# Where a norm's row factor is applied: to the inputs of the projections, or by GpSimd to their results

## The chip, the cores and the metric

One core of a Trainium2 chip. The time is device microseconds of one execution of the program, from three runs of the kernel. TensorE (PE) multiplies, VectorE (DVE), ScalarE (ACT) and GpSimd (POOL) compute on tiles, and SyncE (SP) issues the large transfers.

## What is computed

Two decoder layers on 256 positions of width 2048, all in float32:

```
for layer in range(2):
    h = rms_norm(x, attn_norm_g[layer])            # x * rsqrt(mean(x*x) + eps) * g
    if layer == 0:
        p = h @ even_w_in                          # 6304 columns
        mix = concat(diff_attention(...), rwkv7(...)) @ even_w_out
    else:
        p = h @ odd_w_in                           # 8192 columns
        mix = hgrn2(p, ...) @ odd_w_out
    x = x + mix
    h = rms_norm(x, ffn_norm_g[layer])
    x = x + (silu(h @ w_gate) * (h @ w_up)) @ w_down
return rms_norm(x, final_norm_g)
```

The row factor rsqrt(mean(x*x) + eps) is one number for each position. It can stand in front of a projection or behind it: (f * x * g) @ w = f * ((x * g) @ w).

## The kernel before

Everything lies transposed: features on the 128 partitions, the 256 positions along the free axis. x is 16 slices (k = 0 to 15) of 128 x 256. A **block** is 128 output columns of a projection: 1 MB of weights, 16 tiles of 128 x 128 (12 in the last down pass of an FFN). SP loads it (L280, four buffers). ScalarE rounds it into a high part, half a block at a time (L287), VectorE makes the rest into a low part (L292). TensorE multiplies, for each tile, the high weights with the high and low part of the activations (L322, 512 columns) and the low weights with the high part (L327, 256 columns). Two blocks of high and low parts and two accumulators in PSUM alternate. The result is evacuated by VectorE (L343), which adds the two halves of an accumulator. Each engine works through its own list of instructions in order, and waits on semaphores; the order of the interleaving is written out by hand.

The order of blocks is: two low-rank blocks and 48 even blocks (6 for each of 8 steps), 16 output blocks, FFN 0 in three passes (16, 16 and 12 hidden blocks, gate and up in turn, then 16 down blocks), 64 odd blocks (4 for each of 16 heads), 16 output blocks, FFN 1.

**Norm** (`norm` on ACT, DVE and PE; m = 0 to 4). While the residual blocks in front of it are added up (`square`, L962 and L964), VectorE squares each slice (L969) and adds it to a sum (`add_square`, L694). Then TensorE sums over the partitions with a matrix of ones (L1133), ScalarE makes the factor with Ln and Exp (L451, L453), and for each of 16 slices VectorE makes x * g * factor (L705), ScalarE its high part (L456) and VectorE its low part (L708). TensorE multiplies slice by slice as they come, for the first two blocks at once (L304, L305). Norm 0 has its squares made by ScalarE (L462) and summed in a tree by VectorE. Norm 4 is the output's (L701).

**Even step** (`even_step`; j = 0 to 7). The six results of a step go to r3 (r, k, v) and aqk, av (q, k and v of the attention). They are evacuated by VectorE during the step in front, at places in its list named `evacuate(0)` to `evacuate(4)`, and the last, `evacuate(-1)`, in the step itself. `low(n)` are the low parts of coming blocks. `dense(n)` on TensorE multiplies the next n tiles of the coming step's blocks between the mixer's own matmuls. GpSimd multiplies q and k with a cosine table (L428), and makes six masked copies X of a matrix (L433), one for each level of an inversion. On TensorE, level l is `z(l)` (L1220, waits for X l and for VectorE), then `txt(l)` (L1228, L1229); z(1) also waits for the KTR products of VectorE (L856). VectorE's list around the change, with the lines of the profile: L844, L847, L850, L853, L856, `low(6)`, the attention's mask and row maxima (L872 to L877), `evacuate(1)`, `low(7)`, `level(1)` (L863), `low(8)`.

x shares its memory with the tiles of the even steps, so it is loaded a second time after them, by GpSimd (L443), and VectorE waits for that before the output blocks.

**Odd step** (`odd_step`; h = 0 to 15). hf, hi, hg and hq are evacuated by VectorE, hq in its own step and the others in the step in front. ScalarE makes sigmoids of hf and hg (`gates`, L631, L632) and a logarithm (L639), VectorE a running sum and differences (L1050, L1030, L1032), ScalarE exponentials, VectorE products (L1042), which TensorE waits for (L1380, L1384).

**FFN** (`ffn`). Gate is evacuated to gate32, ScalarE makes Silu of it (L619), up is evacuated to hid32, VectorE multiplies both (L998) and splits the product (L1000, L1002).

Of the kernel before, what the change touches and what calls it, by code (L numbers as in the profile page):

```python
# [13 lines left out]
P = 128  # L14
D = 2048
T = 256
# [69 lines left out]
def build(nc, xT, w_even, w_even_out, w_odd, w_odd_out, w_gu, w_down, consts, gains, par, par_ln, wa_up, g_up, out):  # L86
    with ExitStack() as ctx:
# [17 lines left out]
        ARENA = 17100  # L105
        arena = sb("arena", [P, ARENA])
        x = arena[:, 0:KT * T].rearrange("p (k t) -> p k t", t=T)
# [65 lines left out]
        used[0] = KT * T  # L173
# [16 lines left out]
        used[0] = KT * T  # L190
        sil = take(2, T)
        gate32 = take(2, T)
        hid32 = take(2, T)
        nsq = take(4, T)
        nss = take(T)
        nrs = take(T)
        n32 = take(2, T)
        lamv = take(2, 64)
        sq_all = take(KT, T)
# [43 lines left out]
        for group in (  # L243
            "consts_in x_in x_back credits sq sq_sum sq_total norm_ln norm_rstd h32 h_high h_low out_done",
            "lam_dve lam_act",
            "low_zero low_diff low_mixed low_acts",
            "hid_silu hid_prod hid_high hid_done base_mask",
            "rw_par rw_late rw_d rw_xr rw_xk rw_xv rw_za rw_sig rw_a rw_lw rw_b rw_mid rw_e1 rw_e2 rw_ebm rw_scl rw_omka rw_sq rw_kk",
            "rw_ss rw_ssmax rw_ssln rw_rn rw_kkn rw_t1 rw_k2 rw_at rw_kka rw_bt rw_kt rw_rt rw_rk rw_bonus rw_bv rw_vt rw_vn",
# [129 lines left out]
        def _(sp):  # L379
            sp.dma_start(x, xT).then_inc(S["x_in"], 16)  # L380
            sp.dma_start(gn[:], gains).then_inc(S["consts_in"], 16)
            sp.dma_start(cst[:], consts).then_inc(S["consts_in"], 16)
            for n in range(LOWRANK, EVEN + 6):
                Block(n).load(sp, w_even[n])
# [30 lines left out]
            for q in range(4):  # L415
                sp.wait_ge(S["h32"], 4 * KT + 4 * q + 4)
                sp.dma_start(out[:, 4 * q:4 * q + 4], x[:, 4 * q:4 * q + 4]).then_inc(S["out_done"], 16)
            sp.wait_ge(S["out_done"], 64)


        @block.gpsimd
        def _(pool):
            def even_step(j):

                evacuated(pool, EVEN + 6 * j + 4)
                pool.wait_ge(S["at_end"], j + 1)
                for c in range(2):
                    pool.tensor_tensor(qk[:, c], aqk[:, c], cst[:, C_COS:C_COS + T], ALU.mult).then_inc(S["at_cos"], 1)  # L428
                pool.wait_ge(S["rw_LTR"], 2 * j + 2)
                for l in range(1, LEVELS):  # L430

                    pool.wait_ge(S["rw_Z"], 6 * j + max(l - 2, 0))
                    pool.tensor_tensor(Xb[:, l % 2], LTR[:, :, 0:P], bc(level_mask(l), 4), ALU.mult).then_inc(S["rw_X"], 1)  # L433

            pool.wait_ge(S["consts_in"], 32)
# [4 lines left out]
            even_step(7)  # L440
# [6 lines left out]
        def _(act):  # L447
            def norm(m):
# [11 lines left out]
            act.wait_ge(S["x_in"], 16)  # L460
# [4 lines left out]
            for n in range(2):  # L465
                for half in range(2):
                    Block(LOWRANK + n).high(act, half)
            norm(0)

            act.dma_start(wa, wa_up[0]).then_inc(S["rw_par"], 16)  # L470
            act.dma_start(pj, par[0]).then_inc(S["rw_par"], 16)
            act.dma_start(gu[0:32], g_up[0]).then_inc(S["rw_late"], 16)
            act.dma_start(pln, par_ln[0]).then_inc(S["rw_late"], 16)
            for n in range(2):
                for half in range(2):
                    Block(LOWRANK + n + 2).high(act, half)
# [119 lines left out]
            def square(base, before_norm=False):  # L596

                if before_norm:
                    act.preload_act_table_set("natural_log_exp_and_others")
                at_end = base + KT == TOTAL  # L600
                with act.Fori(0, KT // 4 - at_end) as i:
                    for u in range(4):
                        for half in range(2):
                            Block(base + 2 + u, i, 4).high(act, half)
                for n in range(TOTAL - 2, TOTAL if at_end else 0):
                    for half in range(2):
                        Block(n).high(act, half)

            def ffn(layer):
                norm(1 + 2 * layer)  # L610
                first = 0
                for m, (gate_up, down) in zip(PASSES, FFN[layer]):
                    with act.Fori(0, m // 2) as i:
                        for b in range(2):
# [3 lines left out]
                            Block(gate_up + 2 * b, i, 4).wait_evacuated(act)  # L618
# [4 lines left out]
                    square(down, before_norm=first == FB)  # L623

            square(EVEN_OUT, before_norm=True)
            ffn(0)
# [7 lines left out]
            def odd_step(h, last=False):  # L634
# [33 lines left out]
                if not last:  # L668
                    blocks[4].high(act, 1)
                    evacuated(act, ODD + 4 * h + 6)  # L670
# [7 lines left out]
            evacuated(act, ODD + 2)  # L678
# [4 lines left out]
            square(ODD_OUT, before_norm=True)  # L683
            ffn(1)
# [4 lines left out]
        def _(dve):  # L689
            def add_square(m, k, u):  # L690

                dve.wait_ge(S["sq"], m * KT + k + 1)
                dve.wait_ge(S["sq_sum"], m * (KT + 1) + k + 1)
                dve.tensor_tensor(nss, nss, nsq[:, u], ALU.add).then_inc(S["sq_sum"], 1)  # L694

            def norm(m, gain):
# [767 lines left out]
```

## Time and profile before

| what | value |
|---|---|
| median of 3 runs (2817.59 to 2819.71) | 2817.7 us |
| the profiled execution, time | 2817.83 us |
| the profiled execution, span from first to last instruction | 2816.0 us |
| mean granted clock of TensorE | 0.974 |
| TensorE, VectorE, ScalarE, GpSimd busy | 94%, 70%, 44%, 3% |

A row of the timeline has the start in us, the duration in us (of a whole group where xN stands at its end), the engine, the line of the kernel, the operation, out<-in with the shape, and in brackets how long the engine had been idle before it and what ended that. "x8" at the end means eight instructions merged. Spans on GpSimd are rough.

### The profile page before, as it was taken

To read this page: it belongs to the slowest core of one execution; us is meant where nothing else is said; L and a number is where in the kernel's file an instruction comes from. 1 tells how busy PE (TensorE), PEld (TensorE's weight loads), DVE (VectorE), ACT (ScalarE), POOL (GpSimd) and SP (SyncE) were. 2 spreads that over 40 slices of the span, in tenths; PEclk is the share of its full clock that TensorE was granted. 3 is DMA by queue.
4 is the path that set the end of the run, shared out by engine and by line. 5 is a ranking of instruction groups with operands and counts; after the bars stand their busy time and mean duration, and the time that the engine had idled before them with its cause. 6 is when DMAs were issued, how large, how long until landed. Compare 5 with 4: busy or idle time off the path is not lost.

```text
span 2816.0 us, 44576 instructions
## 1 busy us (share of the span) xinstructions
PE 2654.5 (94%) x15618; PEld 2330.9 (83%) x15618; DVE 1980.4 (70%) x3168; ACT 1242.2 (44%) x1639; POOL 79.1 (3%) x69
## 2 busy tenths in 40 slices
PE   6999999969899999999998999997989999999998
PEld 5888787858788888888887898896878888888887
DVE  6677777755766566656688999997776656655668
ACT  4444344423455334433445655653355434433443
POOL 0111111110000000000000000000000000000000
PEclk9999999988999999999999999998999999999999
DMA  5322222204455555555554444443545555555543
GB/s 220 104 92 92 92 91 92 92 31 163 151 186 188 180 191 182 191 179 188 180 168 165 156 168 152 159 169 105 188 156 184 188 182 192 181 179 192 187 157 134
DMA packets 65259, 439.53 MB, mean 156 GB/s; under 512 B 9377, under 2 KB 10785, under 8 KB 15393
## 3 DMA queue, kind: packets, MB, share of 16 engines
q1 hardware_dynamic: 61200, 435.70, 44.2%
q0 software_dynamic: 144, 2.10, 0.2%
q10 hardware_dynamic: 3840, 0.70, 0.1%
q8 instruction: 52, 0.85, 0.1%
q14 instruction: 23, 0.18, 0.0%
HBM read 436.37 MB, written 2.10 MB: 156 GB/s over the span
## 4 chain that ended last, share of the span: by engine, by line
PE 87%; DVE 9%; issue 2%; ACT 1%; DMA 0%; DVEq 0%; ACTq 0%
PE acc L322 51%; PE acc L327 26%; PE mixer_banks L1220 2%; PE mixer_banks L1384 2%; PE mixer_banks L1229 2%; PE mixer_banks L1228 1%; DVE w_low L292 1%; DVE arena L705 1%; DVE arena L343 1%; DVE h_split L708 1%; PE mixer_banks L1144 1%; DVE arena L856 0%; DVE arena L863 0%; DVE arena L844 0%; PE acc L304 0%
## 5 line engine op out<-in xcount | busy, mean ns | idle before, releaser
L287 ACT ACTIVATE w_high<-w_raw 128x1024 fp32r<-128x1024 f32 x836 | 884.7, 1060 | 1155.3 <-PE acc L327 1143.9
L292 DVE TENSOR_TENSOR w_low<-w_raw,w_high 128x1024 fp32r<-128x1024 f32 x836 | 1021.7, 1223 | 403.7 <-ACT w_high L287 392.7
L322 PE MATMUL acc<-h_split,w_high 128*128 128x512 f32 x4512 | 1184.5, 400 | 9.6 <-DVE arena L343 6.5
L322 PEld LDWEIGHTS acc<-h_split,w_high 128*128 128x128 f32 x4512 | 809.3, 190 | 158.9 <-issue 17.1
L327 PEld LDWEIGHTS acc<-h_split,w_low 128*128 128x128 f32 x4512 | 635.0, 191 | 55.8
L327 PE MATMUL acc<-h_split,w_low 128*128 128x256 f32 x4512 | 652.0, 282 | 0.0
L322 PE MATMUL acc<-mix_split,w_high 128*128 128x512 f32 x1920 | 490.7, 396 | 20.3 <-DVE mix_split L1002 15.9
L322 PEld LDWEIGHTS acc<-mix_split,w_high 128*128 128x128 f32 x1920 | 347.5, 191 | 84.2 <-issue 22.3
L327 PEld LDWEIGHTS acc<-mix_split,w_low 128*128 128x128 f32 x1920 | 267.0, 192 | 20.9
L327 PE MATMUL acc<-mix_split,w_low 128*128 128x256 f32 x1920 | 272.7, 284 | 0.0
L343 DVE TENSOR_REDUCE arena<-acc 128x256 f32<-128x512 f32 x290 | 199.7, 689 | 82.5 <-PE acc L327 82.4
L962 DVE TENSOR_TENSOR arena<-arena,acc 128x256 f32 (+1 forms) x128 | 53.7, 420 | 60.0 <-PE acc L327 60.0
L527 ACT ACTIVATE arena<-mixer_banks 128x512 f32<-128x512 f32 x48 | 28.7, 599 | 123.4 <-PE mixer_banks L1220 123.2
L863 DVE TENSOR_TENSOR arena<-arena,mixer_banks 128x1024 f32<-128x1024 f32 x40 | 48.8, 1221 | 48.7 <-PE mixer_banks L1229 48.7
L1220 PE MATMUL mixer_banks<-arena 128*128 128x128 f32 x384 | 54.2, 285 | 26.1 <-DVE arena L856 18.1
L1229 PE MATMUL mixer_banks<-arena 128*128 128x128 f32 x384 | 73.5, 285 | 0.3 <-ACT arena L527 0.3
L1220 PEld LDWEIGHTS mixer_banks<-arena 128*128 128x128 f32 x384 | 48.2, 196 | 30.3 <-DVE arena L856 13.9
L1228 PE MATMUL mixer_banks<-arena 128*128 128x128 f32 x320 | 66.1, 290 | 3.2 <-ACT arena L527 3.2
L433 POOL TENSOR_TENSOR arena<-arena,constants_sb 128x512 f32<-128x512 f32 x48 | 58.8, 1232 | 301.1 <-DVE arena L844 153.8
L304 PE MATMUL acc<-h_split,w_high 128*128 128x512 f32 x128 | 54.2, 456 | 13.9 <-DVE h_split L708 13.9
L1229 PEld LDWEIGHTS mixer_banks<-arena 128*128 128x128 f32 x384 | 59.8, 202 | 0.4 <-ACT arena L527 0.4
L964 DVE TENSOR_TENSOR arena<-arena,acc 128x256 f32 (+1 forms) x128 | 53.8, 421 | 4.4
(235 smaller groups left out, 1675.6 us busy)
## 6 DMA issues: line engine op xcount, KB each, us to landing
w_raw<-w_gu SPq DMA_DIRECT2D x176, 1024.0 KB, 4.7
w_raw<-w_down SPq DMA_DIRECT2D x64, 1024.0 KB, 4.9
w_raw<-w_odd SPq DMA_DIRECT2D x64, 1024.0 KB, 4.7
w_raw<-w_even SPq DMA_DIRECT2D x50, 1024.0 KB, 4.8
w_raw<-w_down SPq DMA_DIRECT2D x32, 768.0 KB, 4.2
w_raw<-w_even_out SPq DMA_DIRECT2D x16, 1024.0 KB, 4.7
w_raw<-w_odd_out SPq DMA_DIRECT2D x16, 1024.0 KB, 4.7
arena<-xT SPq DMA_DIRECT2D x1, 2048.0 KB, 7.8
```

The costliest lines, as they stand in the source:

```text
L287: act.activation(wh[:, self.res, ks], raw[:, self.raw, ks], ACT.Copy).then_inc(high_done, 1)
L292: dve.tensor_tensor(wl[:, self.res, ks], raw[:, self.raw, ks], wh[:, self.res, ks].bitcast(F32), ALU.subtract).then_inc(low_done, 1)
L304: pe.matmul(acc[self.acc][:, 0:2 * T], wh[:, self.res, k], flat(split[:, k]), start=k == 0, stop=stop)
L322: pe.matmul(acc[self.acc][:, 0:2 * T], wh[:, self.res, k], flat(split[:, k]), start=k == 0, stop=k == self.kt - 1)
L327: last = pe.matmul(acc[self.acc][:, 0:T], wl[:, self.res, k], split[:, k, 0], start=False, stop=k == self.kt - 1, skip_group_check=True)
L343: dve.reduce_sum(dst, acc[self.acc].rearrange("p (s t) -> p t s", s=2), AX.X).then_inc(evac_done, 1)
L433: pool.tensor_tensor(Xb[:, l % 2], LTR[:, :, 0:P], bc(level_mask(l), 4), ALU.mult).then_inc(S["rw_X"], 1)
L964: dve.tensor_tensor(x[:, k], x[:, k], b, ALU.add).then_inc(evac_done, 1)
L1220: last = pe.matmul(bank(2)[:, n * P:(n + 1) * P], Xb[:, l % 2, n], TT[:, n, 0], start=True, stop=True)
L1228: pe.matmul(o[:, 0:P], TT[:, n, 1], Zs[:, n], start=True, stop=True)
L1229: last = pe.matmul(o[:, P:2 * P], Zs[:, n], TT[:, n, 1], start=True, stop=True)
L1384: prod = pe.matmul(pm[:, l * T + c * P:l * T + (c + 1) * P], XX[:, l or 7, cols], XX[:, l, cols], start=True, stop=True)
```

## The change

The inputs of the projections are split without the factor. As soon as a slice of x is final, ScalarE makes the high part of x * g (`high_part`) and VectorE the low part (`low_part`). TensorE runs the first block after a norm slice by slice, then half of the second, then the matmul with ones, then the rest of the second. GpSimd multiplies each result of a projection by the factor after VectorE has evacuated it (`scale`), which in the FFN is done to gate before Silu and to Silu's result after it. Whoever read an evacuated result waits for GpSimd's count (`even_scaled`, `hg_scaled`, `gate_scaled`, `hid_scaled`) in place of the evacuation. The squares for the sums are made by ScalarE and added by GpSimd (`add_squares`). x and the factor have memory of their own, so the second load goes away. At the start x comes in four parts around the first weights, and the matrix of ones is set by VectorE. Several semaphores are merged under new names, without another order of the work.

```
         @block.gpsimd
         def _(pool):
-            def even_step(j):
-                evacuated(pool, EVEN + 6 * j + 4)
+            def scale(n, dst, done):
+                evacuated(pool, n)
+                pool.tensor_tensor(dst, dst, nrs, ALU.mult).then_inc(S[done], 1)
+            def add_squares(m, rounds):
+                pool.memset(nss, 0.0).then_inc(S["sq_sum"], 1)
+                with pool.Fori(0, rounds) as i:
+                    for u in range(4):
...
+                        pool.tensor_tensor(nss, nss, nsq[:, u], ALU.add).then_inc(S["sq_sum"], 1)
+            def even_step(j, more=True):
+                def scale_next(u):
+                    if more or u < 0:
+                        scale(EVEN + 6 * j + 6 + u, even_dst[u], "even_scaled")
+                scale_next(-1)
+                pool.wait_ge(S["even_scaled"], 6 * j + 7)
                 pool.wait_ge(S["at_end"], j + 1)
                 for c in range(2):
                     pool.tensor_tensor(qk[:, c], aqk[:, c], cst[:, C_COS:C_COS + T], ALU.mult).then_inc(S["at_cos"], 1)
+                scale_next(0)
+                scale_next(1)
                 pool.wait_ge(S["rw_LTR"], 2 * j + 2)
                 for l in range(1, LEVELS):
                     pool.wait_ge(S["rw_Z"], 6 * j + max(l - 2, 0))
                     pool.tensor_tensor(Xb[:, l % 2], LTR[:, :, 0:P], bc(level_mask(l), 4), ALU.mult).then_inc(S["rw_X"], 1)
+                    if l == 4:
+                        scale_next(2)
+                scale_next(3)
+                scale_next(4)
+            def ffn(layer):
+                pool.wait_ge(S["norm_rstd"], 2 + 2 * layer)
...
+                            scale(Block(gate_up + 2 * b, i, 4).n, gate32[:, b], "gate_scaled")
+                            pool.wait_ge(S["hid_silu"], first + 2 * i + b + 1)
+                            pool.tensor_tensor(sil[:, b], sil[:, b], nrs, ALU.mult).then_inc(S["hid_scaled"], 1)
...
+                add_squares(2 + 2 * layer, KT // 4)
...
-            pool.dma_start(x, xT).then_inc(S["x_back"], 16)
...
+            with pool.Fori(0, NHG - 1) as h:
+                for u, dst in enumerate((hq, hf, hi, hg)):
+                    scale(Block(ODD + 3 + u, h, 4).n, dst, "hg_scaled")
...
         @block.scalar
...
-                for k in range(KT if m < 4 else 0):
-                    act.wait_ge(S["h32"], m * KT + k + 1)
-                    act.activation(hh[:, k], n32[:, k % 2], ACT.Copy).then_inc(S["h_high"], 1)
+            def high_part(k, gain):
+                act.activation(hh[:, k], x[:, k], ACT.Copy, scale=gain).then_inc(S["h_high"], 1)
...
+            for half in range(2):
+                Block(LOWRANK).high(act, half)
+            for q in range(4):
+                act.wait_ge(S[f"x_in{q}"], 16)
+                for k in range(4 * q, 4 * q + 4):
+                    high_part(k, gn[:, G_ATT0 + k:G_ATT0 + k + 1])
+            for half in range(2):
+                Block(LOWRANK + 1).high(act, half)
             for q in range(4):
                 act.activation(sq_all[:, 4 * q:4 * q + 4], x[:, 4 * q:4 * q + 4], ACT.Square).then_inc(S["sq"], 4)
...
+                for k in range(KT):                                   # square(base, norm, gain)
+                    for half in range(2 if base + k + 2 < TOTAL else 0):
+                        Block(base + k + 2).high(act, half)
+                    Block(base + k).wait_evacuated(act)
+                    if gain is not None:
+                        high_part(k, gn[:, gain + k:gain + k + 1])
+                    act.wait_ge(S["sq_sum"], norm * (KT + 1) + k - 2)
+                    act.activation(nsq[:, k % 4], x[:, k], ACT.Square).then_inc(S["sq"], 1)
...
         @block.vector
...
+            def low_part(k, gain):
+                dve.scalar_tensor_tensor(hl[:, k], x[:, k], gain, hh[:, k].bitcast(F32), ALU.mult, ALU.subtract).then_inc(S["h_low"], 1)
...
-                        dve.tensor_tensor(nsq[:, u], x[:, k], x[:, k], ALU.mult).then_inc(S["sq"], 1)
-                        add_square(norm, k, u)
+                    if gain is not None:
+                        dve.wait_ge(S["h_high"], norm * KT + k + 1)
+                        low_part(k, ...)
...
         @block.tensor
             def norm(m):
+                first = (LOWRANK, FFN[0][0][0], ODD, FFN[1][0][0], None)[m]
+                if m < 4:
+                    for k in range(KT):
+                        pe.wait_ge(S["h_low"], m * KT + k + 1)
+                        Block(first).tile(pe, k, hs)
+                    Block(first + 1).products(pe, 0, hs)
                 pe.wait_ge(S["sq_sum"], (m + 1) * (KT + 1))
                 pe.matmul(bank(0)[:, 0:T], ones, nss, start=True, stop=True).then_inc(S["sq_total"], 1)
                 if m < 4:
-                    for k in range(KT):
-                        pe.wait_ge(S["h_low"], m * KT + k + 1)
-                        Block(first).tile(pe, k, hs, (1, 2))
-                        Block(first + 1).tile(pe, k, hs, (0, 1))
+                    Block(first + 1).products(pe, 1, hs)
```

## Rows read from the trace of the kernel before

**Rows 1.** The page's busy times: engine, us, share, instructions.

```profile
PE 2654.5 (94%) x15618; PEld 2330.9 (83%) x15618; DVE 1980.4 (70%) x3168; ACT 1242.2 (44%) x1639; POOL 79.1 (3%) x69
```

**Rows 2.** Timeline of TensorE around norms 1, 2 and 3.

```profile
739.91 1.22 PE L1133 MATMUL mixer_banks<-arena,constants_sb 128*128 128x256 f32 x2 [3.29 <-DVE arena L694]
...
759.99 2.09 PE L322 MATMUL acc<-h_split,w_high 128*128 128x512 f32 x8 [2.65 <-DVE arena L343]
...
1500.72 1.22 PE L1133 MATMUL mixer_banks<-arena,constants_sb 128*128 128x256 f32 x2 [3.82 <-DVE arena L694]
...
1519.45 2.08 PE L322 MATMUL acc<-h_split,w_high 128*128 128x512 f32 x8 [1.11 <-DVE arena L343]
...
1522.32 2.00 PE L322 MATMUL acc<-h_split,w_high 128*128 128x512 f32 x8
...
1525.12 2.00 PE L322 MATMUL acc<-h_split,w_high 128*128 128x512 f32 x8
...
2044.92 0.70 PE L1133 MATMUL mixer_banks<-arena,constants_sb 128*128 128x256 f32 x2 [3.29 <-DVE arena L694]
...
2064.48 2.08 PE L322 MATMUL acc<-h_split,w_high 128*128 128x512 f32 x8 [2.78 <-DVE arena L343]
```

**Rows 3.** Timeline of ScalarE, norm 1: Exp, later table load.

```profile
741.67 0.42 ACT L453 ACTIVATE arena<-arena 128x256 f32<-128x256 f32 x1
...
755.63 1.28 ACT L287 ACT_TABLE_LOAD   x1
```

**Rows 4.** Timeline of the start: squares, TensorE's sum, first ordinary block.

```profile
8.65 3.89 ACT L462 ACTIVATE arena<-arena 128x1024 f32<-128x1024 f32 x4 [5.99 <-DMA arena<-xT]
...
17.74 1.19 PE L1133 MATMUL mixer_banks<-arena,constants_sb 128*128 128x256 f32 x2 [17.74 <-DVE arena L725]
...
42.10 3.61 PE L322 MATMUL acc<-h_split,w_high 128*128 128x512 f32 x8 [2.99 <-ACT w_high L287]
```

**Rows 5.** Timeline of VectorE before the output blocks of layer 0.

```profile
652.80 0.27 DVE L975 MEMSET arena<- 128x256 f32 x1 [8.59 <-DMA arena<-xT]
```

**Rows 6.** Timeline of TensorE in an even step.

```profile
151.75 0.70 PE L1177 MATMUL mixer_banks<-arena,constants_sb 128*128 128x256 f32 x2 [1.91 <-ACT arena L500]
...
170.69 1.16 PE L1220 MATMUL mixer_banks<-arena 128*128 128x128 f32 x8 [2.12 <-DVE arena L856]
```

**Rows 7.** Timeline of VectorE, same step: `evacuate(1)`, `low(7)`.

```profile
173.87 0.69 DVE L343 TENSOR_REDUCE arena<-acc 128x256 f32<-128x512 f32 x1
174.48 1.22 DVE L292 TENSOR_TENSOR w_low<-w_raw,w_high 128x1024 fp32r<-128x1024 f32 x1
```

**Rows 8.** Timeline of GpSimd: two cosine products, a masked copy.

```profile
72.71 2.41 POOL L428 TENSOR_TENSOR arena<-arena,constants_sb 128x256 f32<-128x256 f32 x2 [72.25 <-DVE arena L343]
...
171.93 1.09 POOL L433 TENSOR_TENSOR arena<-arena,constants_sb 128x512 f32<-128x512 f32 x1 [3.58 <-PE mixer_banks L1220]
```

**Rows 9.** Timeline of VectorE beside GpSimd's copies at 165.76 to 168.35.

```profile
166.26 1.13 DVE L850 TENSOR_TENSOR arena<-arena,constants_sb 128x512 f32<-128x512 f32 x1
167.43 2.00 DVE L853 TENSOR_TENSOR arena<-constants_sb,arena 128x1024 f32<-128x1024 f32 x1
```

**Rows 10.** Timeline: the prep chain's last product, TensorE's first use.

```profile
159.79 0.43 DVE L828 TENSOR_TENSOR arena<-arena 128x256 f32<-128x256 f32 x1
...
161.27 1.14 PE L1188 MATMUL mixer_banks<-arena 64*128 64x256 f32 x8
```

**Rows 11.** Timeline of VectorE and TensorE in an odd step.

```profile
1717.11 0.68 DVE L343 TENSOR_REDUCE arena<-acc 128x256 f32<-128x512 f32 x1
...
1724.67 1.29 DVE L1042 TENSOR_TENSOR arena<-arena 128x128 f32<-128x128 f32 x6
...
1726.48 0.39 PE L1380 MATMUL mixer_banks<-arena 128*128 128x128 f32 x2
```

**Rows 12.** Timeline of VectorE in the FFN's loop.

```profile
1059.25 0.69 DVE L343 TENSOR_REDUCE arena<-acc 128x256 f32<-128x512 f32 x1 [0.47 <-PE acc L327]
...
1065.65 0.43 DVE L998 TENSOR_TENSOR arena<-arena 128x256 f32<-128x256 f32 x1
```

More of the change, by code:

```diff
@@ L594, in _, with square, ffn @@
             even_step(7, even_block(7), more=False)
-            def square(base, before_norm=False):
-                if before_norm:
-                    act.preload_act_table_set("natural_log_exp_and_others")
+            def square(base, norm=None, gain=None):
                 at_end = base + KT == TOTAL
[L601 to L609, printed above, removed]
+                if norm is None:
+                    with act.Fori(0, KT // 4) as i:
+                        for u in range(4):
+                            for half in range(2):
+                                Block(base + 2 + u, i, 4).high(act, half)
+                    return
+                act.preload_act_table_set("natural_log_exp_and_others")
+                for k in range(KT):
[6 more added lines that the diff above has]
+                    act.activation(nsq[:, k % 4], x[:, k], ACT.Square).then_inc(S["sq"], 1)
+            def ffn(layer, gain):
                 norm(1 + 2 * layer)
@@ L622, in ffn @@
                     first += m
-                    square(down, before_norm=first == FB)
-            square(EVEN_OUT, before_norm=True)
-            ffn(0)
+                    square(down, 2 + 2 * layer if first == FB else None, gain)
+            square(EVEN_OUT, 1, G_FFN0)
+            ffn(0, G_ATT1)
             norm(2)
@@ L715, in _ @@
             dve.memset(c_ln08, math.log(1.0 - LAM_INIT))
+            dve.memset(ones, 1.0)
             dve.memset(c_shift, LOG_SHIFT / 2 * math.log(2.0)).then_inc(S["credits"], 1)
+            dve.wait_ge(S["gains_in"], 16)
+            for half in range(2):
+                Block(LOWRANK).low(dve, half)
+            for k in range(KT):
+                dve.wait_ge(S["h_high"], k + 1)
+                low_part(k, gn[:, G_ATT0 + k:G_ATT0 + k + 1])
+            for half in range(2):
+                Block(LOWRANK + 1).low(dve, half)
             dve.wait_ge(S["sq"], KT)
@@ L954, in _, with square @@
             added = [0]
-            def square(base, kt=KT, norm=None):
+            def square(base, kt=KT, norm=None, gain=None):
                 def one(k, u, this, ahead):
@@ L1122, in _ @@
             odd_step(NHG - 1, last=True)
-            square(ODD_OUT, norm=3)
-            ffn(1, G_FFN1)
-            norm(4, G_FIN)
+            square(ODD_OUT, norm=3, gain=G_FFN1)
+            ffn(1, None)
+            dve.wait_ge(S["norm_rstd"], 5)
+            for k in range(KT):
+                dve.scalar_tensor_tensor(x[:, k], x[:, k], gn[:, G_FIN + k:G_FIN + k + 1], nrs, ALU.mult, ALU.mult).then_inc(S["h32"], 1)
         @block.tensor
```

215 lines of the change are left out of this document (109 added, 106 removed).

## The prediction

> **What bounds the kernel now.** I read the page's busy shares first: TensorE is busy 94% of the span and GpSimd almost never [rows 1], so an edit pays where TensorE waits and costs where it makes TensorE wait. Next I read the instruction timeline of TensorE around the four norms, where it stands still or runs slowly. Then I read an even step and an odd step on all engines, because there GpSimd gets new work and the question is who waits for it. One size serves throughout: a dense half block (8 weight tiles, high and low part) takes 2.80 us (1522.32 to 1525.12), so two blocks take 11.2 us [rows 2]. In both kinds of step dense work and mixer work are interleaved by hand on TensorE.
>
> **Norms 1 to 3: what goes.** A norm's stretch runs from the end of the last product in front of it (the start of the L1133 matmul less its idle time) to the restart of ordinary block products. It is 736.62 to 759.99, 1496.90 to 1519.45 and 2041.63 to 2064.48, that is 23.4, 22.6 and 22.9 us [rows 2]. Each holds two blocks, 11.2 us of work, so 12.2, 11.4 and 11.7 us are lost, 35.2 together. They go to the square and sum of the last block, the factor, and a tile rate set by VectorE's and ScalarE's splitting.
>
> After the change the high and low parts of x times gain are made block by block beside the products in front. Count from t0, the end of the last product. Block 15 of x is evacuated, scaled and split some 3 us later, and TensorE wants it after 15 tiles, 5 us on, so the first block runs at full rate. After the first half of the second block (8.4 us) comes the ones-matmul. From its start to the end of the factor's Exp took 739.91 to 742.09, 2.2 us, of which the matmuls took 1.22; they took 0.70 in norm 3 [rows 2, 3], so I take 1.7. ScalarE is held in its queue meanwhile, with the high parts of the third block behind that wait. VectorE's low part, and behind it the evacuation of the first block, follow. From the table load to the restart this chain took 755.63 to 759.99, 4.4 us [rows 2, 3]. So the restart is at t0 + 14.5, 3.3 over the 11.2 us of work. In front of the odd stage no table load (1.28) stands there, which leaves 2.0. Kept: 3.3 + 2.0 + 3.3 = 8.6. Gained: **26.6 us**, bounds 20 (the first restarts are late by more GpSimd steps) to 30.
>
> **Norm 0.** Before, the first undisturbed block starts at 42.10 [rows 4]. After, ScalarE does in order: two high halves at about 1.0 from about 7 us (the first weights then stand behind 0.7 MB; the squares started when 2 MB of x had come, at 8.65), 16 high parts at about 0.4 (as the Exp of the same shape [rows 3]), two more halves, the squares in 3.9 [rows 4], as long apiece as a half. That is 21.3. The tree of sums took from 12.54 to the ones-matmul at 17.74, 5.2, and the matmuls 1.2 [rows 4], which gives 27.7. The second half of a block takes 2.8 to 5.6 (a cold start), so the next block starts at 31 to 33.5. Gained: **10 us**, bounds 6 to 13.
>
> **The reload of x.** VectorE waited 8.59 us for it before the first output block [rows 5], but TensorE had two blocks to multiply and loses nothing: 0, at best 1 gained.
>
> **Even steps: what is added.** GpSimd now works in this order: the last scale of the step, two cosine products, scale 0, scale 1, then the six masked copies X, with scale 2 after the fourth. Scale 1 waits until VectorE has evacuated that block. VectorE does this after the KTR products and the attention's row maxima. TensorE's z(1) waits for X 1, so X 1 now stands behind an evacuation that used to come after z(1). In the step at 145 to 215 us, z(1) starts at 170.69, after 2.12 us of idling for VectorE's KTR (L856) [rows 6]; the evacuation in question starts at 173.87 and ends at 174.56 [rows 7]. The order is the same in each of the first seven steps; the eighth has no next blocks.
>
> Prices on GpSimd: a 128x512 product takes 1.09, two 128x256 products took 2.41 with VectorE in between, so one takes about 0.7 with its neighbours aside [rows 8]. Who yields to whom: the 1024-column operation with two SBUF inputs at 167.43 took 2.00 beside such a GpSimd product, and the equally long one at 174.48 took 1.22 [rows 7, 9]. I read this as one blocking the other.
>
> With blocking: the low part at 174.48 ends at 175.70, the scale at 176.4, X 1 at 177.5, and z(1) starts at 177.6, which is 6.9 later. X 1 and X 2 no longer block VectorE at 166 to 169 (0.78 on the row above, and the operation of half the length in front of it, at 166.26, took 1.13 where half of 1.22 was due [rows 9]), which brings the evacuation forward by 1.2; the scale and the two cosine products now fall into VectorE's unbroken run before 160 and block it three times by 0.6. Net 7.4 us. Without any blocking it is 174.56 - 1.2 + 0.2 + 0.7 + 1.1 = 175.3, 4.6 later. TensorE has nothing else to do there: its next instruction is z(1), and everything behind it in its queue, dense tiles too, moves with it. After z(1) it ran without a wait to the end of the step, so nothing gives the time back. I take 7.4 because the 2.00 us row is of exactly such a pair: 7 x 7.4 = **52 us lost**, bounds 7 x 4.6 = 32 and 7 x 8.5 = 60 (a slower clock after 8 us of idling). TensorE's earlier wait, for the last of the prep chain (159.79 + 0.42, wanted at 161.27 [rows 10]), has 1 us of slack against 1.8 of blocking; that 0.8 is inside the 7.4. In the eighth step, where TensorE waits for this chain anyway, it costs 1.5 (0 to 3).
>
> The Trainium skill ("SBUF — State Buffer", section "SBUF: two separate sides") says that GpSimd and VectorE share one port pair, and that whoever starts first, a GpSimd operation or a VectorE one with two SBUF inputs, holds it for the whole instruction while the other fully blocks. It speaks against this change; by it the stall is the 7.4 us, and with a port shared evenly it would be the 4.6 us. The row of 2.00 us agrees with it.
>
> **Odd steps.** Four scales a head. VectorE's timeline of a head shows almost no pause. The scale of q follows its evacuation at 1717.11 and meets a run of small two-input products: VectorE loses 0.6 (0 to 0.7). The last of its products ends at 1725.96 and TensorE wants it at 1726.48 [rows 11], so 0.4 is free with the semaphore: 0.2 a head, **3 us** in 16 heads. If the scale of the gate also holds up ScalarE's sigmoids by 0.65, it is 0.85 a head, 14 in all; the lower bound is 0.
>
> **FFN.** Gate's evacuation at 1059.25 to the product with up at 1065.65 is 6.4 us [rows 12]. The new chain in it is the evacuation 0.7, a low part in the way 1.2, scale 0.7, Silu 0.4 (as the Exp), scale 0.7: 3.7. It costs 0 while that cover stands; were it exceeded, each microsecond would count 88 times. The last down pass has VectorE one square and one sum shorter and one split longer: 0.
>
> **The end.** The sum of the last square is made on GpSimd (0.7) instead of VectorE (0.43 for such a length [rows 12]), with one more hand-over: 0.4 lost (0 to 1).
>
> **Sum.** The profiled execution took 2817.83 us (span 2816.0), and the median of the runs is 2817.7, so no correction: 2817.8 - 26.6 - 10 + 52 + 1.5 + 3 + 0.4 = **2838.1 us**.
>
> **Rivals.** (1) *The stall is short or is given back.* Place: z(1). If the two engines do not block each other and ScalarE and VectorE, running ahead during the stall, save TensorE the 1.9 us that it waits for them early in a step (L1177 [rows 6]), a step costs 4.6 - 1.9 = 2.7, in all 19: 2817.8 - 36.6 + 19 + 0.4 = 2801. Faster by over 0.2% from under 4.4 us a step. For it: the timeline's ends on GpSimd are rough. Against it: the order of the queues, which no duration changes. With 4.6 and nothing back it is 2814, no change. (2) *VectorE becomes the bound of the odd steps*: 14 instead of 3, and the upper price of the stall, 2849 to 2860. For it: VectorE's lack of pauses there. (3) *The norms' gap stays*: the split is ready, but ScalarE's queue, now with squares, split and norm, holds up the third block longer; only 10 of 26.6 come, 2855. Against it: ScalarE needs 3 us of the 4.2 to 5.6 us of an output block.
>
> **How the numbers follow.** Forecast 0.52 (2825 to 2850); rival 1 0.17 for faster and 0.12 for no change; rival 2 0.12; rival 3 0.07. The range 2806 to 2860 reaches into rival 1 and takes in most of rivals 2 and 3. A measurement of this kernel tells about 0.2% from no change. Faster 0.17, same 0.13, slower 0.70.
>
> **What would show it.** Right: z(1) (L1220's first group) idle for about 8 to 10 us in seven steps with a GpSimd product as releaser, and in the eighth not; norm stretches of 14.5, 13.2 and 14.5 us; VectorE's two-input operations lengthened beside GpSimd's. Wrong: z(1) starting within 2 us of VectorE's last KTR product, a wait inside the FFN loop, or odd steps longer by over 0.9 us each.

## The result, and the profile after

The changed kernel takes 2852.0 us (median of 4 runs, 2843.8 to 2853.0) beside 2817.6 us before: a ratio of 1.0116, 95% interval 1.0101 to 1.0131. The forecast was 2838.1 us with a range of 2806 to 2860. The direction and the main mechanism were right; the time is 14 us above the forecast.

Two executions of the changed kernel were profiled, of 2843.8 and of 2852.1 us. The second one stands at the median and is used here unless the text says otherwise. Busy times, and the chain that ended last (the work that set the end of the program, followed back from its last instruction), from its page (busy times before: [rows 1]):

```profile
PE 2667.1 (94%) x15618; PEld 2340.9 (82%) x15618; DVE 1973.5 (69%) x2973; ACT 1270.7 (45%) x1703; POOL 450.2 (16%) x426
...
PE 78%; issue 14%; POOL 3%; DVE 3%; ACT 1%; DMA 0%; POOLq 0%; DVEq 0%; ACTq 0%; SPq 0%
```

The same chain before:

```profile
PE 87%; DVE 9%; issue 2%; ACT 1%; DMA 0%; DVEq 0%; ACTq 0%
```

TensorE, VectorE and ScalarE are about as busy as before, and GpSimd is still busy for only 16%. What is new is that GpSimd has a share (3%) of the chain that ended last. (Issue is time for which the page names no releaser; why its share grew is not known.) The stages show where the time went. The table takes the starts of the same TensorE instructions in both traces and gives the difference of each stretch, after minus before, in us. The last down pass of an FFN is counted with what follows it, the norm or the end:

| stretch | predicted | measured |
| --- | --- | --- |
| start to the first even step | -10 | -9.6 |
| seven even steps | +52 | +58.1 |
| eighth even step | +1.5 | +4.35 |
| norms 1, 2, 3 with the blocks in front of them | -26.6 (-8.9, -9.4, -8.4 before rounding) | -9.2, -8.2, -8.4 |
| FFN passes | 0 | +4.7 |
| odd steps | +3 | +3.55 |
| end | +0.4 | -0.9 |
| sum | +20.3 | +34.3 |

**The even step.** TensorE's timeline in the step from 381.9 to 463.4 us: the score products, then z(1); and z(1) of the eighth step:

```profile
404.91 0.50 PE L1269 MATMUL mixer_banks<-arena 64*128 64x128 f32 x4 [1.67 <-DVE arena L909]
...
414.75 2.07 PE L1280 MATMUL mixer_banks<-arena 128*128 128x128 f32 x8 [7.66 <-POOL arena L465]
...
645.93 2.05 PE L1280 MATMUL mixer_banks<-arena 128*128 128x128 f32 x8 [3.44 <-DVE arena L918]
```

z(1) waits 7.66 us, and its releaser is GpSimd's masked copy X (L465), where it was VectorE's KTR product with 2.12 us [rows 6]. In the seven steps with next blocks the idle time is 6.0 to 7.7 us, each with GpSimd as releaser; in the eighth it is VectorE again. The score products of the kernel before, in the step of [rows 6]:

```profile
166.40 0.50 PE L1209 MATMUL mixer_banks<-arena 64*128 64x128 f32 x4 [1.31 <-DVE arena L847]
```

From them to z(1) it took 170.69 - 166.40 = 4.29 us before, and it takes 414.75 - 404.91 = 9.84 us now. The idle time varies with the modelled end of the matmul in front; this distance does not. GpSimd and VectorE in the same step, first the preparation chain, then the stall:

```profile
392.42 1.65 POOL L438 TENSOR_TENSOR arena<-arena,norm_scale 128x256 f32<-128x256 f32 x1 [9.42 <-DVE arena L345]
394.02 1.79 POOL L458 TENSOR_TENSOR arena<-arena,constants_sb 128x256 f32<-128x256 f32 x2
...
411.93 1.55 POOL L438 TENSOR_TENSOR arena<-arena,norm_scale 128x256 f32<-128x256 f32 x1 [8.34 <-DVE arena L345]
413.44 2.13 POOL L465 TENSOR_TENSOR arena<-arena,constants_sb 128x512 f32<-128x512 f32 x2
```

```profile
393.38 0.96 DVE L873 TENSOR_TENSOR arena<-arena 128x256 f32<-128x256 f32 x1
394.27 0.95 DVE L875 TENSOR_TENSOR arena<-arena 128x256 f32<-128x256 f32 x1
395.14 0.95 DVE L879 TENSOR_TENSOR arena<-arena 128x256 f32<-128x256 f32 x1
396.13 0.42 DVE L881 SCALAR_TENSOR_TENSOR arena<-arena 128x256 f32<-128x256 f32 x1
...
411.16 0.69 DVE L345 TENSOR_REDUCE arena<-acc 128x256 f32<-128x512 f32 x1
411.77 1.22 DVE L294 TENSOR_TENSOR w_low<-w_raw,w_high 128x1024 fp32r<-128x1024 f32 x1
```

Read the stall from the end: VectorE evacuates block 1 at 411.16, GpSimd's scale of it starts at 411.93 and lasts until 413.48 beside VectorE's low part, X 1 follows, and z(1) starts at 414.75. In the preparation chain (VectorE's unbroken run of products ahead of the score products) three VectorE products of 256 columns take 0.95 us where the next one takes 0.42: one for each of GpSimd's three products (a scale and two cosines).

**Norm 1.** TensorE, ScalarE and VectorE from the first tile of the first block to the restart (before: [rows 2, 3]):

```profile
789.22 0.40 PE L306 MATMUL acc<-h_split,w_high 128*128 128x512 f32 x1
...
797.68 0.60 PE L1199 MATMUL mixer_banks<-arena,constants_sb 128*128 128x256 f32 x2
...
803.62 2.67 PE L324 MATMUL acc<-h_split,w_high 128*128 128x512 f32 x8 [2.55 <-DVE arena L345]
...
798.83 0.42 ACT L517 ACTIVATE norm_scale<-norm_scale 128x256 f32<-128x256 f32 x1
799.26 1.28 ACT L289 ACT_TABLE_LOAD   x1
800.56 2.00 ACT L289 ACTIVATE w_high<-w_raw 128x1024 fp32r<-128x1024 f32 x2
...
801.65 1.23 DVE L294 TENSOR_TENSOR w_low<-w_raw,w_high 128x1024 fp32r<-128x1024 f32 x1 [8.97 <-ACT w_high L289]
802.79 0.69 DVE L345 TENSOR_REDUCE arena<-acc 128x256 f32<-128x512 f32 x1
```

The stretch is 803.62 - 789.22 = 14.4 us, where it was 23.4. Behind the factor's Exp stand, in ScalarE's queue, a table load and the third block's high parts, then VectorE's low part and the evacuation for which TensorE waits 2.55 us.

### The profile page after: what moved, and what is told of

It is laid out like the page before. It is cut to its first block, busy times and chain, and to the rows that moved or that the text cites. A ratio compares the mean times of both kernels' runs of the same rounds, so it can differ in the third digit from the quotient of the medians.

```text
span 2842.0 us, 45329 instructions
## 1 busy us (share of the span) xinstructions
PE 2657.1 (93%) x15618; PEld 2333.0 (82%) x15618; DVE 1973.2 (69%) x2973; ACT 1270.3 (45%) x1703; POOL 439.7 (15%) x426
## 4 chain that ended last, share of the span: by engine, by line
PE 78%; issue 14%; DVE 3%; POOL 3%; ACT 1%; DMA 0%; POOLq 0%; DVEq 0%; SPq 0%; ACTq 0%
PE acc L324 48%; PE acc L329 25%; PE mixer_banks L1446 2%; POOL arena L465 1%; POOL arena L438 1%; PE mixer_banks L1280 1%; PE mixer_banks L1289 1%; PE mixer_banks L1288 1%; PE acc L306 0%; POOL arena L458 0%; DVE arena L345 0%; PE mixer_banks L1204 0%; DVE w_low L294 0%; DVE arena L925 0%; DMA w_raw<-w_even 0%
## 5 line engine op out<-in xcount | busy, mean ns | idle before, releaser
L294 DVE TENSOR_TENSOR w_low<-w_raw,w_high 128x1024 fp32r<-128x1024 f32 x836 | 1055.3, 1263 | 434.1 <-ACT w_high L289 424.3
L324 PE MATMUL acc<-h_split,w_high 128*128 128x512 f32 x4576 | 1203.1, 400 | 9.6 <-DVE arena L345 9.6
L324 PEld LDWEIGHTS acc<-h_split,w_high 128*128 128x128 f32 x4576 | 821.5, 191 | 162.1 <-issue 15.8
L329 PEld LDWEIGHTS acc<-h_split,w_low 128*128 128x128 f32 x4576 | 646.9, 191 | 57.1
L329 PE MATMUL acc<-h_split,w_low 128*128 128x256 f32 x4576 | 664.0, 283 | 0.0
L438 POOL TENSOR_TENSOR arena<-arena,norm_scale 128x256 f32<-128x256 f32 x202 | 216.9, 1074 | 1907.0 <-DVE arena L345 1905.8
L925 DVE TENSOR_TENSOR arena<-arena,mixer_banks 128x1024 f32<-128x1024 f32 x40 | 48.8, 1221 | 95.9 <-PE mixer_banks L1289 95.9
L1280 PEld LDWEIGHTS mixer_banks<-arena 128*128 128x128 f32 x384 | 53.2, 214 | 61.9 <-issue 54.8
L447 POOL TENSOR_TENSOR arena<-arena 128x256 f32<-128x256 f32 x64 | 60.3, 942 | 280.7 <-ACT arena L684 280.7
L480 POOL TENSOR_TENSOR arena<-arena,norm_scale 128x256 f32<-128x256 f32 x88 | 93.7, 1065 | 58.3 <-ACT arena L696 58.3
L1025 DVE TENSOR_TENSOR x_residual<-x_residual,acc 128x256 f32 (+1 forms) x128 | 53.6, 419 | 59.7 <-PE acc L329 59.7
L465 POOL TENSOR_TENSOR arena<-arena,constants_sb 128x512 f32<-128x512 f32 x48 | 54.0, 1132 | 98.7 <-PE mixer_banks L1280 92.2
```

The lines of the kernel that those rows point to most:

```text
L294: dve.tensor_tensor(wl[:, self.res, ks], raw[:, self.raw, ks], wh[:, self.res, ks].bitcast(F32), ALU.subtract).then_inc(low_done, 1)
L324: pe.matmul(acc[self.acc][:, 0:2 * T], wh[:, self.res, k], flat(split[:, k]), start=k == 0, stop=k == self.kt - 1)
L329: last = pe.matmul(acc[self.acc][:, 0:T], wl[:, self.res, k], split[:, k, 0], start=False, stop=k == self.kt - 1, skip_group_check=True)
L438: pool.tensor_tensor(dst, dst, nrs, ALU.mult).then_inc(S[done], 1)
L447: pool.tensor_tensor(nss, nss, nsq[:, u], ALU.add).then_inc(S["sq_sum"], 1)
L480: pool.tensor_tensor(sil[:, b], sil[:, b], nrs, ALU.mult).then_inc(S["hid_scaled"], 1)
```

## The experiments

Times are medians beside runs of the kernel before on the same chip (2818.0 us in the first four, 2818.1 us in the last three).

**1. Only the order of GpSimd's queue undone** (`x_first`):

```diff
                 for c in range(2):
                     pool.tensor_tensor(qk[:, c], aqk[:, c], ...)
-                scale_next(0)
-                scale_next(1)
                 pool.wait_ge(S["rw_LTR"], 2 * j + 2)
                 for l in range(1, LEVELS):
...
+                    if l == 2:
+                        scale_next(0)
+                        scale_next(1)
```

> The changed kernel with one thing moved: in each even step GpSimd issues X 1 and X 2 ahead of the scales of the next step's blocks 0 and 1, not behind them; all products stay. Queue-order theory: z(1) waits for VectorE's KTR products again (idle near 2 us), about 6.6 us a step come back in seven steps, and 0.8 a step stays for GpSimd's products blocking VectorE in the preparation chain: 2852 - 46 = 2806 us (2798 to 2815). Port theory (the stall is VectorE being blocked by the added products, wherever they stand): at most 15 us come back, 2837 us or more, and z(1) stays idle for over 5 us.

Measured: 2801.0 us, ratio to before 0.9942 (0.9929 to 0.9955), so 51 us came back by moving two lines: more than the stall's 38.6 us. In the profiled execution, the slowest of the five (2808.3 us), the seven steps are 46.9 us shorter than in the changed kernel: 38.6 from the score products to z(1), and 8.3 behind, where the matmuls are fast again (z(1) itself 1.16 us for 2.07). TensorE's timeline, score products and z(1):

```profile
376.82 0.50 PE L1270 MATMUL mixer_banks<-arena 64*128 64x128 f32 x4 [1.67 <-DVE arena L910]
...
381.11 1.16 PE L1281 MATMUL mixer_banks<-arena 128*128 128x128 f32 x8 [2.09 <-DVE arena L919]
```

z(1) follows the score products after 4.29 us, as it did before, with VectorE as releaser and 2.1 us of idling; in the changed kernel it was 9.84. Every added product is still there, so the stall was the order of the queue; that the added products block VectorE wherever they stand does not explain it. What does not come back is the start of the score products: 23.04 us behind the start of the step, as in the changed kernel (23.03) and against 21.09 before.

**2. Only the order, without a product** (`before_x_waits`), the kernel before with one wait:

```diff
+                if more:
+                    evacuated(pool, EVEN + 6 * j + 7)
                 pool.wait_ge(S["rw_LTR"], 2 * j + 2)
```

> The kernel before with a wait alone: in seven even steps GpSimd waits for VectorE's evacuation of the next step's block 1 before it makes X 1; no product is added. Queue-order theory: z(1) comes 3.9 to 5.1 us later, idle 6 to 7 us, 7 x 4.6 = 32 us lost: 2850 us (2845 to 2860 with slower matmuls after the pause). Port theory: without added products nothing is lost, 2818 to 2823 us.

Measured: 2855.7 us, ratio 1.0131 (1.0117 to 1.0146), 38 us lost. Score products and z(1):

```profile
400.86 0.50 PE L1211 MATMUL mixer_banks<-arena 64*128 64x128 f32 x4
...
410.10 2.07 PE L1222 MATMUL mixer_banks<-arena 128*128 128x128 f32 x8 [7.07 <-POOL arena L435]
```

The distance is 9.24 us instead of 4.29: 4.95 us by the wait alone. In the changed kernel it is 5.55. In both kernels the evacuation starts 6.25 us behind the score products (407.11 here, 411.16 there), so X 1 and X 2 have left VectorE's way in both, and the other 0.6 go to the scale that stands between the evacuation and X. The wait is most of the stall, from both sides.

**3. The preparation chain freed too** (`x_and_cos_first`), on top of experiment 1:

```diff
-                scale_next(-1)
                 pool.wait_ge(S["even_scaled"], 6 * j + 7)
...
                     if l == 2:
+                        scale_next(-1)
                         scale_next(0)
                         scale_next(1)
```

> As x_first, and the scale of the attention value (the last scale of the step) also moved behind X 2, so that GpSimd's two cosine products come ahead of it and nothing of the added work lies in VectorE's preparation chain. If that chain loses 0.8 us a step to GpSimd's products, as the prediction's term has it: 6 us less than x_first, near 2800. If its 1 us of slack covers them, the same time as x_first within 2 us, and the idle time ahead of the score products (1.7 us in the changed kernel, 1.3 before) does not change.

Measured: 2796.1 us, ratio 0.9922 (0.9909 to 0.9934), 4.9 us below experiment 1; the runs of the two (2791.7 to 2800.7 and 2799.9 to 2808.3) just touch. The traces show it more plainly: the score products start 21.96 us into the step, 1.08 earlier (9.6 us in seven steps), and TensorE idles 1.31 us ahead of them instead of 1.67:

```profile
373.61 0.50 PE L1270 MATMUL mixer_banks<-arena 64*128 64x128 f32 x4 [1.31 <-DVE arena L910]
...
363.69 0.42 DVE L874 TENSOR_TENSOR arena<-arena 128x256 f32<-128x256 f32 x1
364.03 0.42 DVE L876 TENSOR_TENSOR arena<-arena 128x256 f32<-128x256 f32 x1
364.37 0.42 DVE L880 TENSOR_TENSOR arena<-arena 128x256 f32<-128x256 f32 x1
```

The three products are at 0.42 us again: it was GpSimd beside them that held them. There was no slack that covered this. The 0.9 us that are left against before show in VectorE's list at the step's start, where the cosine products now fall:

```profile
352.93 1.42 POOL L457 TENSOR_TENSOR arena<-arena,constants_sb 128x256 f32<-128x256 f32 x2 [0.16 <-POOL arena L438]
...
353.67 0.82 DVE L1001 TENSOR_SCALAR mix_split<-arena 128x256 f32 x1 [0.16 <-DVE arena L999]
...
355.20 0.15 DVE L842 TENSOR_SCALAR small<-arena 128x1 f32<-128x1 f32 x1
355.59 0.96 DVE L843 TENSOR_TENSOR arena<-arena 128x768 f32<-128x768 f32 x1 [0.23 <-issue]
```

VectorE's rounding takes 0.82 instead of 0.30 us beside the cosines. L843 starts 0.39 us behind L842, where the same pair was 0.07 apart before (362.20 and 362.27): a pause for which the trace names no releaser. That is 0.52 + 0.32 = 0.84 of the 0.9; the pause is in the changed kernel too (384.89 and 385.28). No run took these two away, so this part is read from the rows. TensorE also waits 0.47 us at the start of the step for GpSimd's last scale, but it does so in the changed kernel as well, and there its next wait ends 6.51 us into the step, as before.

**4. The changed kernel again** (`after_again`), unaltered:

> The changed kernel unaltered, beside the others on the same chip, to have its even step, norms and clock in a second trace. Expected 2852 us; the profiled execution shown (2844) was 8 us quicker than its sister runs. If the 8 us are TensorE's granted clock, this trace has the same idle times and longer matmuls in a few places; if they are a stall, one idle time is longer.

Measured: 2852.2 us. It shows where the profile of 2843.8 us was quicker: the stretch from z(1) of the eighth step to the output blocks took 51.5 us here and 44.9 there; before took 48.8. Busy times by stretch (PE, PEld, DVE, ACT, POOL, then PEclk, the granted clock; here, then the quicker one, then before):

```profile
645.93:697.44 51.51, 37.00 (x197) 31.92 (x198) 16.03 (x32) 12.64 (x33) 4.67 (x5) 0.70 0.00 0
```

```profile
644.25:689.14 44.89, 28.93 (x197) 25.16 (x198) 16.02 (x32) 12.65 (x33) 4.88 (x5) 0.92 0.00 0
```

```profile
595.83:644.58 48.75, 34.03 (x198) 29.35 (x198) 16.03 (x32) 12.64 (x33) 4.64 (x5) 0.78 0.00 0
```

The same matmuls are busy for 37.0, 28.9 and 34.0 us at 0.70, 0.92 and 0.78 of full clock, and the other engines' work is the same to 0.2 us. So 6.6 of the 8 us between the two profiles are the clock in this stretch, in which TensorE has no dense work to fill its pauses.

**5. The norm's remaining gap** (`third_block_first`), on top of experiment 3, on ScalarE:

```diff
+                for half in range(2):
+                    Block(FFN[layer][0][0] + 2).high(act, half)
                 norm(1 + 2 * layer)
...
+            for half in range(2):
+                Block(ODD + 2).high(act, half)
             norm(2)
```

(the same high halves are left out of the first turn of the loops behind)

> x_and_cos_first with one more move, on ScalarE: at norms 1 to 3 the high halves of the third block are made ahead of the factor's Ln and Exp, not behind them. The prediction's theory of the norm's stretch (14.5 us of which 11.2 are work, because the third block's high parts wait in ScalarE's queue behind the factor, and VectorE's low part and the evacuation behind them): the restart comes right behind the second half of the second block, 2.6 us earlier in norms 1 and 3 and 1.2 in norm 2, 6.4 us in all: 2796 - 6 = 2790 us (2785 to 2792, the lower end if the first matmuls behind the pause, 2.67 instead of 2.00 us, are quicker too). Rival (the factor itself is what is late, with GpSimd's scale of the first block behind it): no change, 2796.

Measured: 2786.4 us, ratio 0.9894 (0.9876 to 0.9913), 9.7 us below experiment 3 and 1.1% below the kernel before: the best version here. Norm 1, ScalarE and TensorE:

```profile
739.12 1.06 ACT L289 ACTIVATE w_high<-w_raw 128x1024 fp32r<-128x1024 f32 x1 [1.76 <-PE acc L307]
742.31 0.48 ACT L516 ACTIVATE norm_scale<-mixer_banks,small 128x256 f32<-128x256 f32 x1 [2.13 <-PE mixer_banks L1210]
...
741.92 2.20 PE L324 MATMUL acc<-h_split,w_high 128*128 128x512 f32 x8
743.95 1.11 PE L329 MATMUL acc<-h_split,w_low 128*128 128x256 f32 x8
744.90 2.00 PE L324 MATMUL acc<-h_split,w_high 128*128 128x512 f32 x8
```

The restart at 744.90 follows the second block without a pause, and its first half block takes 2.00 us instead of 2.67. The theory of the 14.5 us stretch holds: ScalarE's queue, and not the factor, was late. It gave 9.7 where 6.4 were expected (runs from 2781 to 2793). In the traces the three stretches are 2.7, 1.4 and 2.7 us shorter, 6.8 together. The first passes behind norms 1 and 3 take 170.4 us where they took 172.0 and 172.1, 3.3 together: without the pause the slow half blocks behind it are gone too.

**6. x loaded again** (`x_reloaded`), the changed kernel with

```diff
             waits(pool, NRW + 1, "rw_end", "at_end")
+            pool.dma_start(x, xT).then_inc(S["x_back"], 16)
...
+            dve.wait_ge(S["x_back"], 16)
             square(EVEN_OUT, norm=1, gain=G_FFN0)
```

> The changed kernel, but x is loaded again at the end of the even stage (into the same place), and VectorE waits for it before the first output block, as in the kernel before. The prediction counted the reload at 0, at best 1 us: the stretch from the first output product to the restart in norm 1 stays at 106.2 us, or grows by up to 1. Rival: VectorE's wait (8.59 us before) reaches TensorE through the evacuation, 2 us or more.

Measured: 2852.3 us, one run. VectorE waits, TensorE does not:

```profile
706.25 1.23 DVE L294 TENSOR_TENSOR w_low<-w_raw,w_high 128x1024 fp32r<-128x1024 f32 x1 [8.84 <-DMA x_residual<-xT]
...
697.77 3.78 PE L324 MATMUL acc<-mix_split,w_high 128*128 128x512 f32 x8 [2.73 <-DVE mix_split L1003]
...
803.98 2.65 PE L324 MATMUL acc<-h_split,w_high 128*128 128x512 f32 x8 [2.54 <-DVE arena L345]
```

803.98 - 697.77 = 106.2 us, as without the reload (803.62 - 697.44). Keeping x on chip is worth 0 us in this run.

**7. More products** (`more_products`), the changed kernel with extra products into spare columns:

```diff
                 evacuated(pool, n)
+                for c in range(more):
+                    pool.tensor_tensor(spare[:, c], dst, nrs, ALU.mult)
                 pool.tensor_tensor(dst, dst, nrs, ALU.mult).then_inc(S[done], 1)
```

(more is 1 for q in the odd steps, 1 for both products in the first FFN, 4 in the second)

> The changed kernel with extra GpSimd products of the same shape into spare columns, ahead of the real ones: in each odd step q's scale is done twice; in the first FFN each of the two products of a block pair is done twice, in the second five times. Odd steps: if GpSimd's product blocks VectorE's small two-input products one after the other (0.55 us a product, and no slack is left), a step grows from 26.53 to 27.1 us, 9 us in all; if q's scale costs by its latency alone, nothing (it is wanted 4 us later). FFN: in the changed kernel's loop the second product ends 2.8 us before VectorE uses it. Twice: 0 us, the first FFN's passes as long as in the changed kernel. Five times: the chain is 5.9 us longer, less 0.7 that the table load covers; some 1 to 2.5 us a pair come through to TensorE, 44 to 110 us in the second FFN.

Measured: 2990.2 us, one run, by stages. The odd stage (restart of norm 2 to the output blocks) takes 443.6 instead of 434.6 us, 9.0 more, as the blocking theory had it: one more product beside VectorE's run of small products costs 0.55 us a head in full. The first FFN with the norm behind it takes 755.8 instead of 754.3 us. TensorE does not idle inside its loops; its wait at the ends of the passes grows from 2.63 to 3.23 us. The second FFN loses 128 us where 44 to 110 were expected:

```profile
2157.38 2.14 PE L326 MATMUL acc<-h_split,w_high 128*128 128x512 f32 x8 [2.29 <-DVE arena L347]
...
2167.61 0.42 ACT L702 ACTIVATE arena<-arena 128x256 f32<-128x256 f32 x1 [6.96 <-POOL arena L442]
2167.94 3.88 ACT L291 ACTIVATE w_high<-w_raw 128x1024 fp32r<-128x1024 f32 x4
...
2169.01 1.60 DVE L296 TENSOR_TENSOR w_low<-w_raw,w_high 128x1024 fp32r<-128x1024 f32 x1 [4.82 <-ACT w_high L291]
```

The expectation followed the chain of the products only. ScalarE's Silu now waits for GpSimd, and four high parts of the next weights stand behind it in ScalarE's queue; a pair of blocks takes 13.9 us (the next such wait of TensorE ends at 2171.27), where two blocks of plain dense work take 11.2.

## Why the prediction was right, and where it was off

**Norms.** The stretches are 14.4, 12.9 and 14.4 us against 14.5, 13.2 and 14.5 predicted, and experiment 5 confirms the reason that was given, ScalarE's queue. Norm 2 alone came out dearer by the table (-8.2 for -9.4): its stretch gained 9.6, but the pass in front of it was 1.4 longer, with a first half block of 2.84 instead of 2.09 us. Rival 3 (the gap stays) is out. The reload at 0 was right.

**The start** gained 9.6 for 10, but in part by luck. ScalarE's first half block starts at 9.34 us instead of about 7, and the next block, forecast at 31 to 33.5, starts later:

```profile
34.15 2.00 PE L324 MATMUL acc<-h_split,w_high 128*128 128x512 f32 x8
```

That is 8.0 us earlier than the 42.10 before. The other 1.6 come from the half block itself, which takes 2.00 us where it took 3.61 [rows 4]; the forecast had not counted them.

**The stall at z(1).** The forecast had z(1) 6.9 us later by the queue less 1.2 for an earlier evacuation, 5.7, and measured is 5.55 against the score products (38.6 us in seven steps). The evacuation does come 1.2 us earlier: 6.25 us behind the score products instead of 173.87 - 166.40 = 7.47. The sign that was named, an idle time of 8 to 10 us, was too high (6.0 to 7.7): it fits the whole 7.4 at z(1), but 1.8 of it fall ahead of the score products, and 2.12 + 5.7 is 7.8. The wait without a product gives 4.95 and the order undone takes it to zero; rival 1 (short, or given back) fails on both. Nothing was given back: from z(1) on the steps are 0.2 to 1.2 us longer than before, and the early wait at which rival 1 had the time come back (L1177, now L1237) ends 6.44 us into the second step in both kernels (151.75 - 145.31 and 149.47 - 143.03).

**The preparation chain.** Blocking three times by 0.6 is 1.8; measured are 3 x 0.53 = 1.6 in the rows, and the score products start 14.5 us later in seven steps, 2.1 each. In the step shown it is 1.95: 1.6 by the blocking and 0.3 by the pause ahead of L842 (384.89 to 385.28) that experiment 3 shows too, which the forecast did not have. Here the reasoning was worse than the number. It looked for the slack at the chain's last product and TensorE's first use of it [rows 10], found 1 us and then argued that 0.8 come through. But VectorE works in one order, and at TensorE's next wait for it, ahead of the score products, no slack was left: in the step that was read, 145 to 215 us, TensorE already idled 1.31 us there (the L1209 row above). A delay of VectorE passes through such a wait undiminished. The sum kept the whole 1.8 and so hid the mistake.

By the Trainium skill ("SBUF — State Buffer", section "SBUF: two separate sides"), whichever of a GpSimd operation and a VectorE operation with two SBUF inputs starts first holds the port pair that the two share for its whole instruction. The trace agrees: three of VectorE's two-input operations are longer by 0.53 us each, and GpSimd's 128x256 product takes 1.55 to 1.65 us when a 1024-column operation of VectorE goes ahead of it, 0.74 with neighbours aside.

**The odd steps.** A head takes 1766.17 - 1739.63 = 26.54 us (the L1442 products of two neighbours), and before took 1726.48 - 1700.14 = 26.34: 0.2, as predicted. VectorE's second product behind the evacuation of q shows it, beside GpSimd's scale (1757.47, 0.85 us), and the next one is free again:

```profile
1757.64 0.83 DVE L1088 TENSOR_TENSOR arena<-arena 128x128 f32<-128x128 f32 x1
1758.39 0.28 DVE L1090 TENSOR_TENSOR arena<-arena 128x128 f32<-128x128 f32 x1
```

0.55 us are lost there, of which the slack of 0.4 absorbs most; the doubled scale of experiment 7 finds the slack used up and costs 0.55 in full. Rival 2 (VectorE bounds the odd steps, 14 us) did not come at one product in VectorE's run; with the second it is there (3.55 + 9.0).

**What was mis-sized: the matmuls behind a pause.** Of the 14 us between forecast and result, 5.0 lie behind z(1) in the seven steps, 2.8 in the eighth step's tail and 4.7 at the entries of three FFN passes. All are matmuls that take longer. z(1) took 1.16 us before [rows 6] and takes 2.07 now. At the restart of norm 1 the clock fell. The rows of the changed kernel, then one of before (columns as above):

```profile
803.60:805.60 2.00, 1.98 (x7) 1.66 (x8) 1.01 (x1) 0.62 (x3) 1.60 (x1) 0.82 0.00 0
805.60:807.60 2.00, 2.00 (x10) 1.84 (x9) 0.96 (x1) 1.95 (x3) 0.73 (x1) 0.50 0.93 258
```

```profile
760.00:762.00 2.00, 2.00 (x9) 1.65 (x10) 1.33 (x2) 1.99 (x4) 0.00 (x0) 1.00 0.01 4
```

Between 805.6 and 807.6 us the granted clock is 0.50 (1.2 instead of 2.4 GHz), after a pause of 2.55 us; before, the pause was 2.65 and the clock behind it 1.00. The forecast set these terms at zero and had the slower clock only in the upper bound of the stall.

The FFN's own term, 0, held: TensorE does not idle inside the loops, and waits 2.63 to 2.65 us at the ends of the passes, as before. The three parts are not equally the change's doing. The 5.0 go away with the stall in experiment 1. The passes behind norms 1 and 3 (3.2 of the 4.7) take 172.0 to 172.1 us in both traces of the changed kernel and in those of experiments 1, 3 and 6, and 170.5 in the two traces that have the norm in front; in experiment 5 the pause is gone, and so is the loss. The other 1.5, at the entry of a down pass, and the eighth step's 2.8 can't be put down to the change: the kernel of experiment 2, whose FFN is that of before, lost 1.4 us at the same entry (3.54 for 2.10 us), and the eighth step's tail differs by 6.6 us between two executions of the changed kernel. What decides between the two levels stays open: z(1) takes 1.16 us after 2.1 us of idling in most steps, and 1.97 and 2.08 in two steps of experiment 3.

**The end** was 0.4 dearer by the wait for the last sum (2.30 us of idling for 1.89), and the rest of the last pass was 1.5 quicker, as its first matmuls ran at a higher clock (the first half block 2.11 instead of 2.56 us; granted 1.00 instead of 0.50 in the 2 us behind it).

## What to carry to other kernels

An instruction added to an idle engine costs what stands behind it in that engine's queue: two products of 0.7 us a step cost 51 us here because they made an older instruction wait for an evacuation (38 us by the wait alone), and two moved lines took a kernel that was 1.2% slower to one that is 0.6% quicker. When an engine is slowed, look for slack at every later wait on it, and above all at those that already idle: a wait with idle time passes the whole delay on. Put the preparation of the next block ahead of a long chain on the same engine, not behind it (9.7 us in experiment 5).

## What the runs showed of the hardware

- GpSimd's products also lengthened a VectorE operation with a single input (the rounding L1001, 0.82 for 0.30 us), not only those with two.
- A GpSimd span in the trace seems to include the time in which it stands behind VectorE: the same 128x256 product shows as 0.74 us with its neighbours aside and as 1.65 us when a 1024-column operation of VectorE starts ahead of it.
- Two executions of one kernel differed by 8 us, 6.6 of them through the clock in one stretch: the tail of the eighth even step, the same work each time, took 51.5 us at a granted clock of 0.70 and 44.9 at 0.92 (44.9 to 53.2 us in the traces of all these kernels).
